# A decoder layer in float32 on eight cores: all four up strips of a group multiplied from split halves

## The chip, the cores and the metric

One Trainium2 chip, eight cores. Each core computes 64 of the 512 rows of the output with a program of its own data and the same instructions; nothing is exchanged. The metric is the device time in microseconds of the slowest core, lower is better.

## What is computed

One layer of a post-norm decoder, float32, 512 tokens of width 1024: self-attention of three kinds of heads, cross-attention into 256 memory tokens, and a gated MLP with a causal convolution of width 3. Each block is added to 1.189 times its input and normalised. The change is in the MLP:

```python
def conv_glu_ffn(x, w_up, conv_w, conv_b, w_down):
    u = x @ w_up                                   # 1024 x 5632
    u = lax.conv_general_dilated(u, conv_w, ...) + conv_b   # depthwise, width 3
    g, val = jnp.split(u, 2, axis=-1)
    return (jax.nn.gelu(g) * val) @ w_down         # 2816 x 1024
...
x = layer_norm(ALPHA * x + conv_glu_ffn(x, w_up[l], conv_w[l], conv_b[l], w_down[l]), ln3_g[l], ln3_b[l])
```

## The kernel before

All weights come as one stream of 130 strips (`UNITS`), each 128 partitions by 1024 float32, 512 KB. SyncE issues the loads in the order of the stream (L562); a strip goes to one of 21 slots (`ring`, `extra`, later the free halves of `prob_rows` and `forget_rows`), and its load waits until the strip that had the slot before is released.

A strip is multiplied in one of two ways. **Split:** ScalarE rounds it into a high part of type float32r (`round_strip`, L1137), VectorE subtracts that from the strip to get the low part (`split_low`, L1447), and TensorE makes three matmuls for each half strip of 512 columns: high input by high weight, high by low, low by high (L1065 in the MLP). The strip's slot is released as soon as the low part is made. There are eight pairs of part buffers, so that ScalarE and VectorE prepare strip n + 8 (of the split ones) when strip n has been used. **Raw:** TensorE multiplies the float32 strip itself with the float32 input `x1`, one matmul instruction a half strip (L1049 for the up strips, L1091 for the down strips). Nothing is prepared, and the slot is released when TensorE is done (`direct_used`).

The MLP is cut in 11 groups. Group i has four up strips (`UNIT_AT["up", 4*i + q]`, q from 0 to 3, the four quarters of the 1024 inputs), summed into one PSUM bank of 66 rows by 512 columns (256 gate, 256 value). ScalarE copies the bank out (`keep_up`, L1372), TensorE turns the copy (`turn_up`, four transposes, L1076), ScalarE and VectorE make the convolution (L1381, L1800, L1804), gelu (L1390) and the product (L1810), and three groups later TensorE multiplies the result with two raw down strips (`down_pair`, L1091). Of the four up strips the first (q = 0) is raw, the others are split (`NATIVE_QUARTERS`).

Every engine's order is written out by hand. TensorE in group i: q = 0, q = 1, `turn_up(i - 1)`, q = 2, q = 3, and from group 3 on a `down_pair`; in group 0 also eight transposes for the residual (L1109). ScalarE and VectorE go through a loop over the same groups, in which `round_ahead` and `split_ahead` prepare the strip eight split strips ahead of each split strip:

```python
            for i in range(GROUPS):
                round_ahead("up", 4 * i)
                if i >= 1:
                    first_taps(i - 1, 0)
                round_ahead("up", 4 * i + 1)
                if i >= 1:
                    first_taps(i - 1, 1)
                round_ahead("up", 4 * i + 2)
                keep_up(i)
```

After `keep_up(0)` ScalarE also copies the residual (L1412, which `turn_up(0)` and `turn_up(1)` wait for) and loads the table for gelu (L1414).

Before group 0 the second normalisation is finished: VectorE makes `x1` in four pairs of tiles (`gain_pair`, L1684), ScalarE rounds a pair to `in_hi` (`round_pair`, L1275), VectorE makes `in_lo` (`low_pair`, L1692). Quarter 0 is used raw in every group, so pair 0 has no high and low part here; the first matmul of the MLP waits for `x1` alone.

Of the kernel before, what the change touches and what calls it, by code (L numbers as in the profile page):

```python
# [43 lines left out]
NQ = OWN + HALO  # L44
# [3 lines left out]
KT = D // P  # L48
# [44 lines left out]
UNIT_AT = {unit: u for u, unit in enumerate(UNITS)}  # L93


NATIVE_QUARTERS = (0,)
NATIVE_QUERIES = (4, 6)
SPLIT_QUARTERS = [q for q in range(4) if q not in NATIVE_QUARTERS]


def is_native(kind, n):

    return kind == "down" or kind == "up" and n % 4 in NATIVE_QUARTERS or kind == "mq" and n in NATIVE_QUERIES


SPLIT_UNITS = [u for u, (kind, n) in enumerate(UNITS) if kind != "mk" and not is_native(kind, n)]
# [70 lines left out]
def place_units():  # L177

    free = [(-N_UNITS + s, s, None) for s in range(RING)]
    slot, before = [], []
    for u in range(N_UNITS):
        free.sort()
        _, s, b = free.pop(0)
        slot.append(s)
        before.append(b)

        free.append((released_at(u), s, u))
        if u == N_FIRST - 1:  # L190
            free += [(N_EARLY, RING + n, -1) for n in range(EXTRA)]
        if UNITS[u] == LATE_AFTER:
            free += [(UNIT_AT["mv", 3], RING + EXTRA + n, -2) for n in range(LATE_EXTRA)]
    return slot, before


SLOT, BEFORE = place_units()
LOADS = [sum(1 for v in range(u + 1) if SLOT[v] == SLOT[u]) for u in range(N_UNITS)]
# [70 lines left out]
UP_BANKS = [6, 7]  # L269
# [12 lines left out]
def build_layer(nc, stream, x_window, x_query, mem_rows, mem_cols, params, tables, last_norm, gate_sums, out):  # L282
# [5 lines left out]
    def sem(name):  # L288
        return ctx.enter_context(nc.semaphore(name))

    with ctx:
# [78 lines left out]
        x1 = tab_rows[:, 2 * SEQ:2 * SEQ + KT * NX].rearrange("p (k q) -> p k q", k=KT)  # L370
        fg = prob[0:FOX, :, :]

        ps = ctx.enter_context(nc.psum_tensor("ps", [P, 8, 512], F32))
# [25 lines left out]
        slot_loaded = [sem(f"slot_loaded{s}") for s in range(RING + EXTRA + LATE_EXTRA)]  # L399
# [19 lines left out]
        direct_used = sem("direct_used")  # L419
# [42 lines left out]
        ln_out = [sem(f"ln_out{n}") for n in range(2)]  # L462
# [29 lines left out]
        in_hi_done = [sem(f"in_hi_done{n}") for n in range(2)]  # L492
        in_lo_done = [sem(f"in_lo_done{n}") for n in range(2)]
# [16 lines left out]
        def slot(u):  # L510
            s = SLOT[u]
            if s < RING:
                return ring[:, s, :]
            if s < RING + EXTRA:
                return extra[:, s - RING, :]
            rows, half = divmod(s - RING - EXTRA, 2)
            return (prob_rows, forget_rows)[rows][:, half * STRIP:(half + 1) * STRIP]

        def part(hi, n):

            p = PART_AT[n]
            for first, high, low in [(SCORED_PARTS, w_hi_last, w_lo_last), (PARTS, w_hi_more, w_lo_more),
                                     (0, w_hi, w_lo)]:
                if p >= first:
                    return (high if hi else low)[:, p - first, :]
# [12 lines left out]
        def parts_wait(engine, n):  # L538

            by_vector = low_by_vector(n)  # L540
            count = sum(1 for m in range(n + 1) if low_by_vector(m) == by_vector)
            engine.wait_ge(part_lo_vec if by_vector else part_lo_pool, count)
# [97 lines left out]
        def _(pe):  # L640
# [74 lines left out]
            mm = pe.transpose(ps[0:NQ, 4, 0:FOX], fg[:, 2, Q0:SEQ], ident[0:FOX, 0:FOX])  # L715
# [183 lines left out]
            for k in range(KT):  # L899
                mm = pe.transpose(ps[0:NX, X1_BANKS[k // 4], (k % 4) * P:(k % 4 + 1) * P], x1[:, k, :], ident[:, :])  # L900
# [139 lines left out]

            def up_native(i, q):

                u = UNIT_AT["up", 4 * i + q]
                pe.wait_ge(slot_loaded[SLOT[u]], 16 * LOADS[u])
                for k in (2 * q, 2 * q + 1):
                    cs = slice((k % 2) * 512, (k % 2 + 1) * 512)
                    mm = pe.matmul(ps[0:NQ, UP_BANKS[i % 2], :], x1[:, k, 0:NQ], slot(u)[:, cs], start=(k == 0),  # L1049
                                   stop=(k == KT - 1))  # L1050
                mm.then_inc(direct_used, 1)

            def up(i, q):
                if is_native("up", q):
                    up_native(i, q)
                    return
                n = SPLIT_OF[UNIT_AT["up", 4 * i + q]]
                hi, lo = part(True, n), part(False, n)
                parts_wait(pe, n)
                for k in (2 * q, 2 * q + 1):  # L1060
                    cs = slice((k % 2) * 512, (k % 2 + 1) * 512)
                    for t, (x, w) in enumerate([(in_hi, hi), (in_hi, lo), (in_lo, hi)]):
                        if i == 0 and k == 2 * q and t == 2:
                            pe.wait_ge(in_lo_done[1], SPLIT_QUARTERS.index(q) + 1)
                        mm = pe.matmul(ps[0:NQ, UP_BANKS[i % 2], :], x[:, k, 0:NQ], w[:, cs],  # L1065
                                       start=(k == 0 and t == 0), stop=(k == KT - 1 and t == 2))
                mm.then_inc(split_used, 1)

            def turn_up(i):
                pe.wait_ge(up_evac, i + 1)  # L1070
                if i >= 2:
                    pe.wait_ge(value_conv, i - 1)
                if i < 2:
                    pe.wait_ge(res_evac, i + 1)
                for j in range(4):
                    mm = pe.transpose(ps[:, UP_T_BANKS[j // 2][i % 2], j % 2 * NQ:(j % 2 + 1) * NQ],  # L1076
                                      up_out[:, i % 2, j * P:(j + 1) * P], ident[0:NQ, 0:NQ])
                mm.then_inc(up_turned, 1)
# [16 lines left out]
            for i in range(GROUPS):  # L1095
                for q in range(4):
                    if q == 0 and i >= 2:
                        pe.wait_ge(up_evac, i - 1)
                    if i == 0 and q in NATIVE_QUARTERS:
                        pe.wait_ge(ln_out[1], q + 1)  # L1100
                    elif i == 0:
                        pe.wait_ge(in_hi_done[1], SPLIT_QUARTERS.index(q) + 1)
                    up(i, q)
                    if q == 1 and i >= 1:
                        turn_up(i - 1)
                if i == 0:

                    for k in range(KT):
                        mm = pe.transpose(ps[0:OWN, RES_BANKS[k // 4], (k % 4) * P:(k % 4 + 1) * P],  # L1109
                                          x1[:, k, HALO:NQ], ident[:, :])  # L1110
                    mm.then_inc(res_turned, 1)
                if i >= DOWN_LAG:
                    down_pair(2 * (i - DOWN_LAG), 0)
                    down_pair(2 * (i - DOWN_LAG), 1).then_inc(direct_used, 2)
# [9 lines left out]
        def _(act):  # L1124
# [147 lines left out]
            def round_pair(n, c):  # L1272

                act.wait_ge(ln_out[n], c + 1)
                act.activation(in_hi[:, 2 * c:2 * c + 2, 0:NQ], x1[:, 2 * c:2 * c + 2, 0:NQ], ACT.Copy)\  # L1275
                    .then_inc(in_hi_done[n], 1)
# [79 lines left out]
            for n in range(FIRST_UP, FIRST_UP + 5):  # L1356
                round_strip(n)
            find_rstd(1, NQ)
            for c in SPLIT_QUARTERS:
                round_pair(1, c)  # L1360
            for n in range(FIRST_UP + 5, FIRST_UP + LATE_PARTS):
                round_strip(n)
# [62 lines left out]
        def _(vec):  # L1425
# [250 lines left out]
            def gain_pair(n, c):  # L1676

                vec.wait_ge(ln_turned[n], c // 2 + 1)
                for k in (2 * c, 2 * c + 1):
                    src = ps[:, NORM_T_BANKS[c // 2], (k % 4) * NQ:(k % 4 + 1) * NQ]  # L1680
                    if n == 0:
                        ins = vec.tensor_scalar(x1[:, k, 0:NQ], src, col(COL_LN[0][0] + k), None, ALU.mult)
                    else:
                        ins = vec.tensor_scalar(x1[:, k, 0:NQ], src, col(COL_LN[1][0] + k), col(COL_LN[1][1] + k),  # L1684
                                                ALU.mult, ALU.add)
                ins.then_inc(ln_out[n], 1)

            def low_pair(n, c):

                ks = slice(2 * c, 2 * c + 2)  # L1690
                vec.wait_ge(in_hi_done[n], (c if n == 0 else SPLIT_QUARTERS.index(c)) + 1)
                vec.tensor_tensor(in_lo[:, ks, 0:NQ], x1[:, ks, 0:NQ], in_hi[:, ks, 0:NQ].bitcast(F32), ALU.subtract)\  # L1692
                   .then_inc(in_lo_done[n], 1)

# [86 lines left out]
            for h in range(2):  # L1781
                vec.tensor_scalar(y_rows[:, 512 * h:512 * (h + 1)], ps[0:NQ, MO_BANKS[h], :], mean_var[:, 0:1],
                                  rstd_col[:, :], ALU.subtract, ALU.mult).then_inc(ln_rows[1], 1)
            gain_pair(1, 0)
            for c in SPLIT_QUARTERS:
                gain_pair(1, c)
                low_pair(1, c)
            split_lows(FIRST_UP + 5, FIRST_UP + LATE_PARTS)
# [54 lines left out]
            for h in range(2):  # L1843
                cs = slice(512 * h, 512 * (h + 1))
# [11 lines left out]
            for h in range(2):  # L1856
                cs = slice(512 * h, 512 * (h + 1))
# [125 lines left out]
```

## Time and profile before

| | us |
|---|---|
| median of 3 runs | 341.11 (340.97 to 341.51) |
| the profiled execution | 341.4 |
| its span on the slowest core, core 6 | 339.6 |
| spans of the eight cores | 335.9 to 339.6 |
| TensorE busy | 319.8 (94%), 1703 matmul records |
| VectorE busy | 202.2 (60%) |
| ScalarE busy | 169.3 (50%) |
| DMA | 74.91 MB, mean 221 GB/s |

Times of rows are microseconds from the span's start on the core that the row is of, here core 6. "PE" is TensorE's matmuls, "DVE" VectorE, "ACT" ScalarE, "SPq" the DMA queue that SyncE feeds. A raw matmul instruction stands as two records. A row of the timeline merges equal instructions that follow each other; the second number is the time from the first start to the last end. Matmuls overlap in the pipeline, so a step is better read from one start to the next than from a duration. In brackets stands how long the engine had been idle, and what ended that.

### The profile page before, as it was taken

The numbers are of one execution on the slowest core, as the hardware profiler recorded it, in microseconds if no ns is written. First come the engines' busy times: TensorE is split into PE (matmuls) and PEld (weight loads), VectorE is DVE, ScalarE is ACT, GpSimd is POOL, SyncE is SP. The second block draws the span as 40 slices with busy tenths as digits, with TensorE's granted clock in tenths as the row PEclk, the third lists the DMA queues.
The fourth block names the chain that finished last, engine by engine and source line by source line (L and its number), as shares of the span: only waits on it lengthen the run. The fifth ranks groups of instructions, "written<-read, shape, count | busy, mean of one in ns | idle before, by whom it ended". The sixth has DMA issues, their size and how long they took to land.

```text
span 339.6 us, 4723 instructions; the slowest of 8 cores (335.9 to 339.6 us)
## 1 busy us (share of the span) xinstructions
PE 319.8 (94%) x1703; PEld 215.3 (63%) x1703; DVE 202.2 (60%) x420; ACT 169.3 (50%) x311; POOL 30.8 (9%) x23
## 2 busy tenths in 40 slices
PE   6899999999999999999899999899999999989990
PEld 5676778566676777656569999776555444434430
DVE  2741332858579357579723448778779666555246
ACT  3643231856364244486215557573698566543240
POOL 0029804180000000000000000000000000000000
PEclk9799999999999999999999999999999999999996
DMA  7999967495100031377999940999999999999001
GB/s 177 318 252 360 333 213 241 103 307 175 47 0 2 0 124 65 124 257 245 303 317 362 323 179 10 325 306 326 322 303 347 318 331 341 347 309 345 33 3 31
DMA packets 21094, 74.91 MB, mean 221 GB/s; under 512 B 2373, under 2 KB 2501, under 8 KB 20685
## 3 DMA queue, kind: packets, MB, share of 16 engines
q1 hardware_dynamic: 20618, 71.43, 64.6%
q10 hardware_dynamic: 453, 3.17, 3.2%
q8 instruction: 14, 0.23, 0.3%
q14 instruction: 9, 0.07, 0.1%
HBM read 74.32 MB, written 0.27 MB: 220 GB/s over the span
## 4 chain that ended last, share of the span: by engine, by line
PE 69%; DMA 14%; DVE 8%; SPq 3%; issue 2%; POOL 1%; ACT 1%; DVEq 0%; ACTq 0%
PE ps L689 12%; PE ps L732 12%; DMA prob_rows<-stream 10%; PE ps L671 9%; PE ps L1065 7%; DMA tab_rows<-tables 4%; PE ps L924 4%; PE ps L765 4%; PE ps L1049 3%; PE ps L1091 3%; PE ps L984 2%; DVE w_lo L1447 2%; PE ps L799 2%; PE ps L935 2%; PE ps L968 2%
## 5 line engine op out<-in xcount | busy, mean ns | idle before, releaser
L1137 ACT ACTIVATE w_hi<-ring 128x1024 fp32r<-128x1024 f32 x42 | 43.5, 1055 | 34.2 <-PE ps L671 13.0
L1447 DVE TENSOR_TENSOR w_lo<-ring,w_hi 128x1024 fp32r<-128x1024 f32 x33 | 40.7, 1257 | 9.1 <-ACT w_hi L1137 8.6
L671 PE MATMUL ps<-x_hi,w_hi 128*128 128x512 f32 x64 | 26.9, 420 | 3.6 <-DVE x_lo L1465 2.8
L1214 ACT ACTIVATE prob_rows<-prob_rows,neg_max 66x512 f32<-66x512 f32 x20 | 14.4, 722 | 23.1 <-DVE neg_max L1569 23.1
L689 PE MATMUL ps<-w_hi,x_hi 128*128 128x512 f32 x64 | 25.9, 405 | 0.0
L671 PE MATMUL ps<-x_hi,w_lo 128*128 128x512 f32 x64 | 25.8, 403 | 0.0
L671 PE MATMUL ps<-x_lo,w_hi 128*128 128x512 f32 x64 | 25.7, 402 | 0.0
L689 PE MATMUL ps<-w_lo,x_hi 128*128 128x512 f32 x64 | 25.0, 391 | 0.0
L689 PE MATMUL ps<-w_hi,x_lo 128*128 128x512 f32 x64 | 24.9, 390 | 0.0
L610 POOL TENSOR_TENSOR w_lo<-ring,w_hi 128x1024 fp32r<-128x1024 f32 x9 | 21.4, 2403 | 23.8 <-ACT w_hi L1137 23.8
L1381 ACT ACTIVATE bias_rows<-ps,cols 128x64 f32<-128x64 f32 x44 | 15.0, 402 | 16.1 <-PE ps L1076 16.1
L1498 DVE TENSOR_TENSOR k_lo<-ps,k_hi 128x512 fp32r<-128x512 f32 x8 | 5.5, 692 | 26.7 <-ACT k_hi L1143 26.7
L1569 DVE CUSTOM_DVE_ANT_0 prob_rows<-ps,bias_rows 66x512 f32<-66x512 f32 x20 | 13.4, 682 | 11.6 <-issue 11.3
L671 PEld LDWEIGHTS ps<-x_hi,w_hi 128*128 128x128 f32 x64 | 12.5, 195 | 10.7 <-issue 3.2
L1091 PE MATMUL ps<-ring,mem_q_flat 128*64 128x512 f32 x56 | 17.3, 602 | 0.0
L1800 DVE SCALAR_TENSOR_TENSOR bias_rows<-ps,cols,bias_rows 128x64 f32<-128x64 f32 x44 | 10.4, 277 | 10.7 <-ACT bias_rows L1381 10.7
L1447 DVE TENSOR_TENSOR w_lo_more<-ring,w_hi_more 128x1024 fp32r<-128x1024 f32 x11 | 13.3, 1220 | 4.7 <-ACT w_hi_more L1137 4.7
L1065 PE MATMUL ps<-w_hi,in_hi 128*66 128x512 f32 x34 | 16.0, 470 | 0.0
L1049 PE MATMUL ps<-ring,tab_rows 128*66 128x512 f32 x32 | 15.3, 602 | 0.0
L689 PEld LDWEIGHTS ps<-w_hi,x_hi 128*128 128x128 f32 x64 | 12.0, 188 | 5.3 <-issue 2.9
L1447 DVE TENSOR_TENSOR w_lo_last<-ring,w_hi_last 128x1024 fp32r<-128x1024 f32 x12 | 14.5, 1221 | 1.0 <-ACT w_hi_last L1137 1.0
L671 PEld LDWEIGHTS ps<-x_hi,w_lo 128*128 128x128 f32 x64 | 12.4, 194 | 2.8
(243 smaller groups left out, 718.5 us busy)
## 6 DMA issues: line engine op xcount, KB each, us to landing
ring<-stream SPq DMA_DIRECT2D x95, 512.0 KB, 11.8
extra<-stream SPq DMA_DIRECT2D x19, 512.0 KB, 14.8
prob_rows<-stream SPq DMA_DIRECT2D x8, 512.0 KB, 15.3
forget_rows<-stream SPq DMA_DIRECT2D x6, 512.0 KB, 15.9
x_raw<-x_window SPq DMA_DIRECT2D x8, 256.0 KB, 7.5
ring<-stream SPq DMA_DIRECT2D x4, 256.0 KB, 6.8
mem_t<-mem_cols ACTq DMA_DIRECT2D x1, 1024.0 KB, 11.7
mem_tok<-mem_rows ACTq DMA_DIRECT2D x1, 1024.0 KB, 16.1
```

Source lines behind the costliest of these rows:

```text
L610: pool.tensor_tensor(part(False, n), slot(u), part(True, n).bitcast(F32), ALU.subtract).then_inc(part_lo_pool, 1)
L671: mm = pe.matmul(ps[:, bank, :], w[:, rows], x[:, k, :], start=(k == 0 and t == 0), stop=(k == KT - 1 and t == 2))
L689: mm = pe.matmul(ps[:, tok, :], x[:, 2 * q + k, ts], w[:, cs], start=(q == 0 and k == 0 and t == 0), stop=(q == 3 and k == 1 and t == 2))
L732: mm = pe.matmul(ps[0:width, banks[h], :], x[:, n, 0:width], w[:, cs], start=(n == 0 and t == 0 and fresh), stop=(n == KT - 1 and t == 2))
L765: mm = pe.matmul(ps[0:NQ, S_BANK[m], :], q[rows, kt, :], k[rows, kt, :], start=(t == 0), stop=(t == 2))
L1049: mm = pe.matmul(ps[0:NQ, UP_BANKS[i % 2], :], x1[:, k, 0:NQ], slot(u)[:, cs], start=(k == 0), stop=(k == KT - 1))
L1065: mm = pe.matmul(ps[0:NQ, UP_BANKS[i % 2], :], x[:, k, 0:NQ], w[:, cs], start=(k == 0 and t == 0), stop=(k == KT - 1 and t == 2))
L1091: mm = pe.matmul(ps[OWN * j:OWN * (j + 1), DOWN_BANKS[h], :], gated[:, i + j, :], slot(u)[:, cs], start=(i == 0), stop=(i == FT - 2), skip ...
L1137: act.activation(part(True, n), slot(u), ACT.Copy).then_inc(part_hi, 1)
L1214: act.activation(row, row, ACT.Exp, bias=neg_max[:, m:m + 1], scale=-1.0, accum_out=den[:, m:m + 1]).then_inc(exp_done, 1)
L1381: ins = act.activation(conv[:, i % 2, j, :], ps[:, UP_T_BANKS[g][i % 2], j % 2 * NQ + HALO:(j % 2 + 1) * NQ], ACT.Identity, bias=col(COL_C ...
L1447: vec.tensor_tensor(part(False, n), slot(u), part(True, n).bitcast(F32), ALU.subtract)\
```

## The change

`NATIVE_QUARTERS` goes: `is_native` is true for the down strips and two strips of the memory queries alone, so all 44 up strips are split. The branch `up_native` is removed, pair 0 of the second normalisation gets its high and low part like the others, and the first strip waits for these.

```diff
-NATIVE_QUARTERS = (0,)
 NATIVE_QUERIES = (4, 6)
-SPLIT_QUARTERS = [q for q in range(4) if q not in NATIVE_QUARTERS]
...
-    return kind == "down" or kind == "up" and n % 4 in NATIVE_QUARTERS or kind == "mq" and n in NATIVE_QUERIES
+    return kind == "down" or kind == "mq" and n in NATIVE_QUERIES
...
-            def up_native(i, q):
-
-                u = UNIT_AT["up", 4 * i + q]
-                pe.wait_ge(slot_loaded[SLOT[u]], 16 * LOADS[u])
-                for k in (2 * q, 2 * q + 1):
-                    cs = slice((k % 2) * 512, (k % 2 + 1) * 512)
-                    mm = pe.matmul(ps[0:NQ, UP_BANKS[i % 2], :], x1[:, k, 0:NQ], slot(u)[:, cs], start=(k == 0),
-                                   stop=(k == KT - 1))
-                mm.then_inc(direct_used, 1)
...
-                if is_native("up", q):
-                    up_native(i, q)
-                    return
...
-                            pe.wait_ge(in_lo_done[1], SPLIT_QUARTERS.index(q) + 1)
+                            pe.wait_ge(in_lo_done[1], q + 1)
...
-                    if i == 0 and q in NATIVE_QUARTERS:
-                        pe.wait_ge(ln_out[1], q + 1)
-                    elif i == 0:
-                        pe.wait_ge(in_hi_done[1], SPLIT_QUARTERS.index(q) + 1)
+                    if i == 0:
+                        pe.wait_ge(in_hi_done[1], q + 1)
...
-            for c in SPLIT_QUARTERS:
+            for c in range(4):
                 round_pair(1, c)
...
-            gain_pair(1, 0)
-            for c in SPLIT_QUARTERS:
+            for c in range(4):
                 gain_pair(1, c)
                 low_pair(1, c)
```

The table of slots and parts is made from the same functions, so it moves too: eight split strips are now two groups, where they were two groups and two thirds. The first up strips (the five that are prepared before the normalisation, and the three behind it) are now strips 0 to 7 of the stream, where they were 1, 2, 3, 5, 6, 7, 9 and 10.

TensorE, a group from 3 on, before: the down strips (L1091), the raw strip (L1049), the first split strip and the four transposes.

```order
L1091 MATMUL ps<-ring,mem_q_flat 64x512 x4
L1049 MATMUL ps<-ring,tab_rows 66x512 x2
L1065 MATMUL ps<-w_hi_more,in_hi 66x512
L1065 MATMUL ps<-w_lo_more,in_hi 66x512
L1065 MATMUL ps<-w_hi_more,in_lo 66x512
L1065 MATMUL ps<-w_hi_more,in_hi 66x512
L1065 MATMUL ps<-w_lo_more,in_hi 66x512
L1065 MATMUL ps<-w_hi_more,in_lo 66x512
L1076 MATMUL ps<-ident,tab_rows 128x66 x4
```

The same place now (L1076 is the down strips, L1050 the split up strips):

```order
L1076 MATMUL ps<-ring,mem_q_flat 64x512 x4
L1050 MATMUL ps<-w_hi_more,in_hi 66x512
L1050 MATMUL ps<-w_lo_more,in_hi 66x512
L1050 MATMUL ps<-w_hi_more,in_lo 66x512
L1050 MATMUL ps<-w_hi_more,in_hi 66x512
L1050 MATMUL ps<-w_lo_more,in_hi 66x512
L1050 MATMUL ps<-w_hi_more,in_lo 66x512
```

Two raw matmuls have become six split ones, in every group.

ScalarE from the last two strips that it rounds ahead of `keep_up(0)` (L1372) to `keep_up(1)`, before; L1412 copies the residual, L1381 is the first tap:

```order
L1137 ACTIVATE w_hi<-extra 128x1024
L1137 ACTIVATE w_hi<-prob_rows 128x1024
L1372 ACTIVATE tab_rows<-ps,cols 66x512
L1412 ACTIVATE mem_t<-ps 64x512 x2
L1414 ACT_TABLE_LOAD
L1137 ACTIVATE w_hi<-prob_rows 128x1024
L1381 ACTIVATE bias_rows<-ps,cols 128x64 x2
L1137 ACTIVATE w_hi<-forget_rows 128x1024
L1381 ACTIVATE bias_rows<-ps,cols 128x64 x2
L1137 ACTIVATE w_hi_more<-ring 128x1024
L1372 ACTIVATE tab_rows<-ps,cols 66x512
```

The same place now (L1120 rounds a strip, L1355 is `keep_up`, L1395 the residual, L1364 the first tap):

```order
L1120 ACTIVATE w_hi<-extra 128x1024
L1120 ACTIVATE w_hi<-ring 128x1024 x2
L1355 ACTIVATE tab_rows<-ps,cols 66x512
L1395 ACTIVATE mem_t<-ps 64x512 x2
L1397 ACT_TABLE_LOAD
L1120 ACTIVATE w_hi<-extra 128x1024
L1120 ACTIVATE w_hi_more<-ring 128x1024
L1364 ACTIVATE bias_rows<-ps,cols 128x64 x2
L1120 ACTIVATE w_hi_last<-prob_rows 128x1024
L1364 ACTIVATE bias_rows<-ps,cols 128x64 x2
L1120 ACTIVATE w_hi_last<-prob_rows 128x1024
L1355 ACTIVATE tab_rows<-ps,cols 66x512
```

One more strip is rounded ahead of `keep_up(0)`, and two more ahead of `keep_up(1)`.

VectorE, one group in the middle, before (L1447 a low part, L1800 and L1804 the taps, L1810 the product):

```order
L1447 TENSOR_TENSOR w_lo_more<-ring,w_hi_more 128x1024
L1800 SCALAR_TENSOR_TENSOR bias_rows<-ps,cols,bias_rows 128x64 x2
L1804 SCALAR_TENSOR_TENSOR bias_rows<-ps,cols,bias_rows 128x64 x2
L1447 TENSOR_TENSOR w_lo_last<-extra,w_hi_last 128x1024
L1800 SCALAR_TENSOR_TENSOR bias_rows<-ps,cols,bias_rows 128x64 x2
L1804 SCALAR_TENSOR_TENSOR bias_rows<-ps,cols,bias_rows 128x64 x2
L1447 TENSOR_TENSOR w_lo_last<-ring,w_hi_last 128x1024
L1810 TENSOR_TENSOR mem_q_flat<-bias_rows 128x128
```

And now (L1430 a low part, L1782 and L1786 the taps, L1792 the product):

```order
L1430 TENSOR_TENSOR w_lo_more<-ring,w_hi_more 128x1024
L1430 TENSOR_TENSOR w_lo_last<-ring,w_hi_last 128x1024
L1782 SCALAR_TENSOR_TENSOR bias_rows<-ps,cols,bias_rows 128x64 x2
L1786 SCALAR_TENSOR_TENSOR bias_rows<-ps,cols,bias_rows 128x64 x2
L1430 TENSOR_TENSOR w_lo_last<-ring,w_hi_last 128x1024
L1782 SCALAR_TENSOR_TENSOR bias_rows<-ps,cols,bias_rows 128x64 x2
L1786 SCALAR_TENSOR_TENSOR bias_rows<-ps,cols,bias_rows 128x64 x2
L1430 TENSOR_TENSOR w_lo_more<-extra,w_hi_more 128x1024
L1792 TENSOR_TENSOR mem_q_flat<-bias_rows 128x128
```

There is a fourth low part in the group, at its head.

## Rows read from the trace of the kernel before

**Rows 1.** Spans and granted TensorE clock of three of the eight cores

```profile
core 2: 337.7 us, clock 0.992
core 5: 339.4 us, clock 0.993
core 6: 339.6 us, clock 0.987
```

**Rows 2.** Stretches: length, busy of PE, PEld, DVE, ACT, POOL, clock, DMA share, GB/s

```profile
251.20:257.30 6.10, 6.10 (x27) 3.25 (x26) 5.78 (x14) 6.10 (x13) 0.00 (x0) 1.00 1.02 400
273.00:281.00 8.00, 8.00 (x36) 3.67 (x34) 5.33 (x12) 4.83 (x9) 0.00 (x0) 1.00 1.00 339
...
308.00:316.00 8.00, 8.00 (x36) 3.68 (x34) 2.72 (x13) 2.26 (x7) 0.00 (x0) 1.00 0.85 311
316.00:324.40 8.40, 8.40 (x36) 3.68 (x34) 1.92 (x9) 2.18 (x6) 0.00 (x0) 1.00 0.00 0
```

**Rows 3.** The chain that ended last, in order of time: start, us, what

```profile
251.35 1.72 PE ps L1049 x4
253.07 1.39 PE ps L1065 x6
254.45 0.24 PE ps L1076 x4
...
284.42 16.95 DMA prob_rows<-stream
...
302.36 0.68 ACT tab_rows L1372
...
303.08 0.46 PE ps L1076 x4
303.54 2.78 PE ps L1065 x12
306.32 1.87 PE ps L1091 x8
308.19 1.86 PE ps L1049 x4
```

**Rows 4.** Timeline, TensorE: the raw strips that open groups 7 to 9

```profile
289.81 1.93 PE L1049 MATMUL ps<-ring,tab_rows 128*66 128x512 f32 x4
...
298.65 1.93 PE L1049 MATMUL ps<-ring,tab_rows 128*66 128x512 f32 x4
...
308.12 1.93 PE L1049 MATMUL ps<-ring,tab_rows 128*66 128x512 f32 x4
```

**Rows 5.** Timeline: ScalarE waits for a strip, TensorE for ScalarE's copy

```profile
301.40 1.06 ACT L1137 ACTIVATE w_hi_last<-prob_rows 128x1024 fp32r<-128x1024 f32 x1 [4.57 <-DMA prob_rows<-stream]
...
303.08 0.46 PE L1076 MATMUL ps<-ident,tab_rows 66*128 66x66 f32 x4 [1.10 <-ACT tab_rows L1372]
```

**Rows 6.** Timeline: the entry into group 0

```profile
238.25 1.93 PE L1049 MATMUL ps<-ring,tab_rows 128*66 128x512 f32 x4
...
241.12 0.31 ACT L1275 ACTIVATE in_hi<-tab_rows 128x132 fp32r<-128x132 f32 x1 [0.88 <-DVE tab_rows L1684]
```

**Rows 7.** Timeline: ScalarE in groups 0 and 1, TensorE's start of group 1

```profile
245.05 1.88 PE L1049 MATMUL ps<-ring,tab_rows 128*66 128x512 f32 x4
...
245.13 1.04 ACT L1137 ACTIVATE w_hi<-prob_rows 128x1024 fp32r<-128x1024 f32 x1
246.08 0.66 ACT L1372 ACTIVATE tab_rows<-ps,cols 66x512 f32<-66x512 f32 x1
246.65 1.06 ACT L1412 ACTIVATE mem_t<-ps 64x512 f32<-64x512 f32 x2
...
249.98 0.69 ACT L1381 ACTIVATE bias_rows<-ps,cols 128x64 f32<-128x64 f32 x2
...
253.03 0.69 ACT L1372 ACTIVATE tab_rows<-ps,cols 66x512 f32<-66x512 f32 x1
```

**Rows 8.** Timeline, VectorE, a low part

```profile
283.17 1.23 DVE L1447 TENSOR_TENSOR w_lo<-prob_rows,w_hi 128x1024 fp32r<-128x1024 f32 x1 [2.29 <-ACT w_hi L1137]
```

More of the change, by code:

```diff
@@ L1690, in low_pair @@
                 ks = slice(2 * c, 2 * c + 2)
-                vec.wait_ge(in_hi_done[n], (c if n == 0 else SPLIT_QUARTERS.index(c)) + 1)
+                vec.wait_ge(in_hi_done[n], c + 1)
                 vec.tensor_tensor(in_lo[:, ks, 0:NQ], x1[:, ks, 0:NQ], in_hi[:, ks, 0:NQ].bitcast(F32), ALU.subtract)\
```

## The prediction

> **What bounds the kernel now.** I read the spans of the cores first. Cores 5 and 6 end last, at 339.4 and 339.6 us, two microseconds behind core 2, with the clock within 0.6% of it [rows 1]; so something other than the clock holds these two. Then the stretches of core 6 in the MLP: TensorE is busy for the whole of each at the full clock, the DMA engines are at a share of about 1.00 until 308 us and at 0.00 from 316 us on, VectorE has 5.33 of 8.00 us and ScalarE 4.83 of 8.00 in a middle group, but ScalarE has 6.10 of 6.10 us in group 1 to 2 [rows 2]. Three resources are close to each other here, and TensorE sets the pace. The chain of waits says the same: it runs on TensorE's rows, with one long piece of another kind, a DMA that ends at 301.4 us, behind which it goes on through ScalarE's copy of a bank, L1372, to the transposes, L1076 [rows 3].
>
> One group of TensorE is a sum of pieces of the chain: raw strip 1.72, split strip 1.39, transposes 0.24, two more split strips 2.78, which makes 6.13 us without down strips; with them (1.87, four raw matmuls) the raw strip that follows costs 1.86, and the group 1.86 + 1.39 + 0.25 + 2.78 + 1.87 = 8.15 us [rows 3]. Groups 7 and 8 are longer: 298.65 - 289.81 = 8.84 and 308.12 - 298.65 = 9.47 us [rows 4], 0.69 and 1.32 us over. The reason for the second is in the rows: ScalarE stands 4.57 us for the landing of a strip that it prepares ahead, its copy of the finished bank is queued behind that, and TensorE stands 1.10 us for the copy [rows 5]. These 2.0 us are what cores 5 and 6 have over the others.
>
> **The change, part by part.** The sum is made against the profiled execution, 341.4 us (339.6 of span), 0.3 us over the median of 341.11.
>
> *A strip on TensorE.* Eleven raw strips become split ones. In groups 0 to 2 a raw strip takes 1.72 us and a split one 1.39 [rows 3]: 3 x 0.33 = 1.0 us off. In groups 3 to 10 the raw strip follows the down strips and takes 1.86: 8 x 0.47 = 3.8 us off at most. No row shows a split strip behind down strips; if the extra 0.14 us belongs to whatever comes behind these, it is 8 x 0.33 = 2.6. So between 3.6 and 4.8 us; I take the middle, **-4.2**. The Trainium skill says in "FP8 and Floating Point Precision", section "TensorE Precision Notes", that a true float32 matmul takes four passes through the array. By that rule two raw matmuls are eight passes against six of the split strip, an estimate of 8 x 0.232 = 1.85 us for the strip and 5.1 us for eleven; the rows agree with it behind down strips (1.86) and are 0.13 us under it elsewhere (1.72).
>
> *The entry.* The first matmul starts at 238.25 us, when the first pair of `x1` is there [rows 6]. Now it also needs ScalarE's rounding of the pair, 0.31 us [rows 6], and the hand-over: **+0.35**. The low part of the pair comes as long again later, before the third matmul wants it, two steps of 0.23 us on. A fourth pair delays the end of VectorE's and ScalarE's normalisation work by 0.65 us; that counts in the next part.
>
> *ScalarE in groups 0 and 1.* ScalarE has no idle time here [rows 2], and one rounded strip takes 246.08 - 245.13 = 0.95 us of its queue [rows 7]. `keep_up(0)` starts at 246.08 and the residual's two copies at 246.65, the first done about 0.53 later [rows 7]; `turn_up(0)` waits for both. With the fourth pair (0.65) and one more strip (0.95) the first residual copy is done at 246.65 + 0.53 + 1.60 = 248.8. TensorE wants it after two strips of group 1, which starts about where it did, 245.05 [rows 7] (0.35 later, 0.33 saved): 245.05 + 2 x 1.39 = 247.8. It waits **+1.0**. `keep_up(1)` starts at 253.03 and takes 0.69 [rows 7]; with 0.65 and two more strips it ends at 253.03 + 0.69 + 0.65 + 1.90 = 256.3. TensorE, after its wait, does 0.24 + 2.78 of group 1 and 2.78 of group 2 and is there at 254.6: **+1.6**, rounded with the hand-over. For `keep_up(2)` ScalarE needs four roundings of 0.95, two pairs of taps of at most 0.69 [rows 7] and the copy, 0.57 from start to start: 3.80 + 1.38 + 0.57 = 5.8 us a group. TensorE needs 4 x 1.39 + 0.24 = 5.8 as well; they arrive together at about 262. From group 3 on TensorE's group is 7.7 us and ScalarE is ahead for good. Both waits together are 2.6 us. With an added strip at its full length of 1.04 instead of 0.95, and 0.3 us at the third copy, it is 3.2; if the fourth pair delays nothing, it is 1.6.
>
> *VectorE.* A middle group has 5.33 us of it in 8.00 [rows 2], and a fourth low part adds 1.23 [rows 8]: 6.6 us of 7.7. Nothing waits, but its cover is thin. In groups 1 and 2, which are 5.8 us long, it falls some 0.8 us a group behind; its work is for strips two groups ahead, which covers that.
>
> *DMA and SyncE's queue.* The bytes stay. The slot of a raw up strip was released by TensorE in its group; now the low part releases it two groups ahead, but the other three are released two groups ahead instead of two and two thirds. The loads of the second half therefore wait for about the same groups as now. A strip lands 16 to 17 us after its issue [rows 3], which is ten strips in flight, so a load may be issued some microseconds later without an idle DMA engine: nothing.
>
> *The late strip.* What goes for cores 5 and 6 is their 2.0 us, **-2.0**: the strip that ScalarE stood for ahead of `keep_up(7)`, the second of the last group, is eight split strips ahead, and that is now in group 8 instead of group 7. ScalarE asks for it 6 us later in its order, TensorE runs at most 3 us earlier, and the strip lands at 301.4 as before [rows 5].
>
> Sum: -4.2 + 0.35 + 2.6 - 2.0 = -3.3, which is 338.1 us for an execution like the profiled one, and 338.0 as the median.
>
> **The rivals.** *The DMA stays the bound.* For it: a share of 1.00 in every stretch until 308 us [rows 2], and six strips of 0.52 MB a group at 339 GB/s are 9.3 us of DMA against 7.7 of TensorE, so the stock in the slots shrinks from group to group. Against it: the last strip has landed by 316 us and its matmuls come ten microseconds later. If the wait behind the strip that lands at 301.4 stays, only groups 8 to 10 behind it gain, 3 x 0.40 us: 340.2. The Trainium skill speaks for this rival in "DMA: Bandwidth & Descriptors", section "Where 436 GB/s comes from": loads from HBM are bound at about 358 GB/s a core. By that figure six strips would be 8.8 us, an estimate, still over TensorE's group; the trace agrees that about 340 is all that this stage gets.
>
> *No wait in ScalarE's queue.* If the copies of groups 0 and 1 come in time after all, for which only the 0.6 us that `keep_up(1)` has to spare now speak, that is 341.4 - 4.2 + 0.35 - 2.0 = 335.5.
>
> *Strips cost the same.* Some of the 0.33 us a strip may be how the two kinds overlap at their borders and not what they cost. Then the waits and the late strip nearly cancel: 341.3.
>
> *VectorE becomes the bound, and the kernel slower.* The place is every group from 3 on: low parts, taps and product must be made for ScalarE's gelu and for the parts of two groups ahead. The price is eight times what VectorE's group is over 8.15 us, because the groups then take its time: +0.35 + 2.6 - 1.0 - 2.0 is -0.05, so it decides from 8.15 on. The rows give 6.6, and with waits between the engines in each group it could be more; at 8.4 us the kernel takes 341.4 - 0.05 + 2.0 = 343.3.
>
> That the change does not do what it says is excluded by the order of the instructions: six matmuls for two, one rounding and one low part more a group.
>
> **How the numbers follow.** Forecast 0.62; DMA 0.13; no wait 0.10; same cost 0.08; VectorE 0.07. Predicted is the first, 338.0. Its own bounds are -4.8 with waits of 1.6 (336.6) and -3.6 with 3.2 and half of the late strip (340.2). The range of 336.2 to 340.4 takes in the DMA rival and leaves out VectorE, the same cost and most of no wait. A measurement of this kernel can tell about 0.2%, 0.7 us, from no change: faster is below 340.4, which holds the forecast, no wait and two thirds of DMA: 0.81. Same is 0.10, slower 0.09.
>
> **What would show it.** In the changed profile: a split strip behind down strips of 1.4 to 1.5 us and groups of 7.7 to 7.8 from group 3 on; two waits of TensorE at its transposes, now L1061, for the copies of groups 0 and 1, of about 1.0 and 1.6 us, and none behind a strip that lands late; spans of the cores closer together, since only two of them had the late strip; VectorE near 6.6 us a group. It is wrong if TensorE stands in each group from 3 on, if a DMA is again in the chain near 300 us, or if the waits at the entry come to more than 3.2 us.

## The result: less than half of the forecast's gain, and the profile after

Nineteen timed runs of each kernel, taken in turn: 341.45 us before, 339.82 us after (medians), a ratio of 0.9961 with a 95% interval of 0.9947 to 0.9976. The ratio is of the fast runs: one slow run of each kernel (383.47 us before, 376.21 us after) is left out of it. By the ratio the changed kernel is faster by 0.4%, 1.3 us, and the medians lie 1.6 us apart; 3.3 us were forecast. The profiled execution of the changed kernel took 339.58 us, its slowest core was core 7. Spans and clocks of two cores, as in [rows 1]:

```profile
core 6: 335.8 us, clock 0.987
core 7: 337.4 us, clock 0.985
```

The spans now lie between 335.7 and 337.4 us. The chain that ended last on core 7, in order of time (start, us, what; L1050 a split up strip's matmuls, L1061 the transposes, L1076 the down strips), answers to [rows 3]:

```profile
256.75 0.04 issue
256.79 0.46 PE ps L1061 x4
257.25 5.58 PE ps L1050 x24
262.83 0.25 PE ps L1061 x4
263.08 2.78 PE ps L1050 x12
265.86 1.87 PE ps L1076 x8
267.73 2.93 PE ps L1050 x12
270.65 0.25 PE ps L1061 x4
270.90 2.77 PE ps L1050 x12
```

A group from 3 on is 2.93 + 0.25 + 2.78 + 1.87 = 7.83 us, where it was 8.15 [rows 3]. No DMA is left in this stage. Two strips behind the down strips take 2.93 us, two others 2.78: the extra 0.15 us stayed when the raw strip went. The transposes that follow a wait take 0.46 us here, the others 0.25. Ahead of 256.75 the chain runs on ScalarE from 242.5 us on. TensorE's timeline on core 7 shows the three places where it stands:

```profile
239.04 0.44 PE L1050 MATMUL ps<-w_hi,in_hi 128*66 128x512 f32 x1 [0.39 <-ACT in_hi L1258]
...
249.44 0.43 PE L1061 MATMUL ps<-ident,tab_rows 66*128 66x66 f32 x4 [0.95 <-ACT mem_t L1395]
...
256.79 0.46 PE L1061 MATMUL ps<-ident,tab_rows 66*128 66x66 f32 x4 [1.33 <-ACT tab_rows L1355]
```

The first matmul waits for the rounded pair of inputs, the transposes in group 1 for the residual's copy, those in group 2 for the copy of bank 1. ScalarE's timeline has the cause, and answers to [rows 7]; there is no bracket on any of these rows, so it never stood still:

```profile
245.31 1.04 ACT L1120 ACTIVATE w_hi<-extra 128x1024 fp32r<-128x1024 f32 x1
246.25 1.99 ACT L1120 ACTIVATE w_hi<-ring 128x1024 fp32r<-128x1024 f32 x2
248.15 0.67 ACT L1355 ACTIVATE tab_rows<-ps,cols 66x512 f32<-66x512 f32 x1
248.72 1.06 ACT L1395 ACTIVATE mem_t<-ps 64x512 f32<-64x512 f32 x2
249.80 1.28 ACT L1397 ACT_TABLE_LOAD   x1
...
256.06 0.68 ACT L1355 ACTIVATE tab_rows<-ps,cols 66x512 f32<-66x512 f32 x1
```

Four stretches of core 7 (columns as in [rows 2]): ScalarE is busy throughout the entry, VectorE is busy for the whole 8.00 us from 264 us on and for 7.26 of 7.90 us in the next stretch, and the DMA engines are idle from 316 us on, as before.

```profile
252.50:258.30 5.80, 4.47 (x23) 2.55 (x22) 5.67 (x12) 5.80 (x11) 0.00 (x0) 1.00 1.05 396
...
264.00:272.00 8.00, 8.00 (x39) 4.03 (x37) 8.00 (x19) 7.42 (x14) 0.00 (x0) 1.00 1.01 329
...
275.50:283.40 7.90, 7.90 (x39) 4.00 (x38) 7.26 (x15) 6.03 (x11) 0.00 (x0) 1.00 1.01 333
...
316.00:324.40 8.40, 8.40 (x43) 4.01 (x43) 2.62 (x13) 3.47 (x10) 0.00 (x0) 1.00 0.01 2
```

One measure is used for all kernels below: the **stage**, from the start of the first matmul of the MLP to the start of the last group's transposes, on each core of a profile. Before it is 324.41 - 238.25 = 86.2 us on core 6 and 84.1 on the three cores without a late strip, 84.6 to 85.5 on the other four; after it is 83.3 to 83.4 us on all eight. The 0.4 us ahead of the first matmul lie outside of it.

### The profile page after: what moved, and what is told of

The parts are those of the page before. It is cut to its first block, busy times and chain, and to the rows that moved or that the text cites. A ratio compares the mean times of both kernels' runs of the same rounds, so it can differ in the third digit from the quotient of the medians.

```text
span 337.4 us, 4813 instructions; the slowest of 8 cores (335.7 to 337.4 us)
## 1 busy us (share of the span) xinstructions
PE 315.7 (94%) x1725; PEld 217.6 (65%) x1725; DVE 214.8 (64%) x432; ACT 179.9 (53%) x323; POOL 30.3 (9%) x23
## 4 chain that ended last, share of the span: by engine, by line
PE 80%; DVE 8%; ACT 4%; DMA 3%; issue 3%; SPq 1%; DVEq 0%; ACTq 0%
PE ps L1050 14%; PE ps L669 13%; PE ps L687 12%; PE ps L730 12%; PE ps L1076 6%; PE ps L922 4%; PE ps L763 4%; DMA x_raw<-x_window 3%; PE ps L982 2%; PE ps L797 2%; PE ps L933 2%; PE ps L966 2%; PE ps L778 2%; DVE w_lo L1430 1%; PE ps L644 1%
## 5 line engine op out<-in xcount | busy, mean ns | idle before, releaser
L1120 ACT ACTIVATE w_hi<-ring 128x1024 fp32r<-128x1024 f32 x54 | 56.1, 1056 | 36.0 <-PE ps L669 11.9
L1430 DVE TENSOR_TENSOR w_lo<-ring,w_hi 128x1024 fp32r<-128x1024 f32 x45 | 55.1, 1248 | 11.2 <-ACT w_hi L1120 10.7
L1364 ACT ACTIVATE bias_rows<-ps,cols 128x64 f32<-128x64 f32 x44 | 15.1, 405 | 11.4 <-PE ps L1061 11.4
L1050 PE MATMUL ps<-w_hi,in_hi 128*66 128x512 f32 x48 | 19.4, 404 | 0.4 <-ACT in_hi L1258 0.4
L1050 PE MATMUL ps<-w_hi,in_lo 128*66 128x512 f32 x48 | 18.9, 393 | 0.0
L1050 PE MATMUL ps<-w_lo,in_hi 128*66 128x512 f32 x48 | 18.9, 393 | 0.0
L1430 DVE TENSOR_TENSOR w_lo_more<-ring,w_hi_more 128x1024 fp32r<-128x1024 f32 x14 | 17.0, 1220 | 2.2 <-ACT w_hi_more L1120 2.2
L1430 DVE TENSOR_TENSOR w_lo_last<-ring,w_hi_last 128x1024 fp32r<-128x1024 f32 x12 | 14.6, 1222 | 1.7 <-ACT w_hi_last L1120 1.7
L1782 DVE SCALAR_TENSOR_TENSOR bias_rows<-ps,cols,bias_rows 128x64 f32<-128x64 f32 x44 | 10.4, 281 | 8.1 <-ACT bias_rows L1364 8.1
L1076 PE MATMUL ps<-ring,mem_q_flat 128*64 128x512 f32 x40 | 15.4, 603 | 0.0
```

The lines of the kernel that those rows point to most:

```text
L1076: mm = pe.matmul(ps[OWN * j:OWN * (j + 1), DOWN_BANKS[h], :], gated[:, i + j, :], slot(u)[:, cs], start=(i == 0), stop=(i == FT - 2), skip ...
L1120: act.activation(part(True, n), slot(u), ACT.Copy).then_inc(part_hi, 1)
L1364: ins = act.activation(conv[:, i % 2, j, :], ps[:, UP_T_BANKS[g][i % 2], j % 2 * NQ + HALO:(j % 2 + 1) * NQ], ACT.Identity, bias=col(COL_C ...
L1430: vec.tensor_tensor(part(False, n), slot(u), part(True, n).bitcast(F32), ALU.subtract)\
```

## The experiments

Ratios are to the kernel before on the same chip, from five rounds where an interval stands. The rows come from two sessions, in which the kernel before had medians of 340.87 us (rows 1, 2, 3 and 7) and 341.22 us (the others), so rows are compared by their ratios and stages and not by their medians.

| kernel | median us | ratio, 95% interval | stage, us |
|---|---|---|---|
| changed kernel again | 340.43 | 0.9983, 0.9961 to 1.0006 | 83.3 to 83.4 |
| raw in groups 0 and 1 alone | 337.22 | 0.9897, 0.9870 to 0.9923 | 81.3 |
| copies first in groups 0 and 1 | 341.02 | 1.0008, 0.9986 to 1.0031 | 83.3, on three cores 84.8 |
| copies first in groups 0 to 3 | 337.06 | 0.9899, 0.9862 to 0.9936 | 80.6 to 80.7 |
| the same, table loaded early | 336.69 | 0.9871, 0.9845 to 0.9896 | 80.6 |
| split in groups 0 to 2 alone | 341.96 | 1.0025, 1.0005 to 1.0044 | 85.9 to 86.0 |
| before, copy ahead of the late strip | 340.13 | 0.9981, 0.9960 to 1.0003 | 84.1 to 84.2 |
| before, third strip raw | 340.29, one run | | 84.2 |

**Raw strips at the entry alone.**

```diff
-    return kind == "down" or kind == "up" and n % 4 in NATIVE_QUARTERS or ...
+    return kind == "down" or kind == "up" and n % 4 == 0 and n < 8 or ...
...
-SPLIT_QUARTERS = [q for q in range(4) if q not in NATIVE_QUARTERS]
+SPLIT_QUARTERS = [1, 2, 3, 0]
...
-                if is_native("up", q):
+                if is_native("up", 4 * i + q):
...
+                    elif i == 2 and q == 0:
+                        pe.wait_ge(in_lo_done[1], 4)
...
```

> The first up strip of groups 0 and 1 raw as in the kernel before, all four split from group 2 on; pair 0 is rounded behind the other three. Theory (what the change saves is about 0.33 us a group, and 2.7 us of it are paid back at the entry, in ScalarE's queue): the two waits of TensorE at its transposes in groups 1 and 2 are under 0.3 us together, the first matmul starts as early as before, groups from 3 on stay at 7.82 us, and from the first matmul of the MLP to the last transposes an undisturbed core takes 81 to 81.5 us (before 84.1, changed kernel 83.3). Time 337.7 to 338.5, ratio to before 0.989 to 0.992. Rival (ScalarE is too slow for four roundings a group wherever it starts): the waits move to groups 3 and 4, stage 83 us, ratio 0.996.

Stage (81.3 us) and ratio came as expected; the median of 337.22 us is 0.5 under the range given for it. Who waited for whom on TensorE, from the end of the normalisation on, on its slowest core:

```profile
PE ps L853 <- DVE bias_rows L1784: 0.7, 2, 0.4
```

That is the normalisation itself; nothing in the MLP waits. Nine split strips in place of raw ones shorten the stage by 84.1 - 81.3 = 2.8 us, 0.31 us each: the steady part of the change keeps its worth, and what ate it stood in the first two groups.

**The entry alone.** The complement: four split strips in groups 0 to 2, the first one raw from group 3 on.

```diff
-NATIVE_QUARTERS = (0,)
+NATIVE_QUARTERS = ()
...
-    return kind == "down" or kind == "up" and n % 4 in NATIVE_QUARTERS or ...
+    return kind == "down" or kind == "up" and n % 4 == 0 and n >= 12 or ...
...
-                if is_native("up", q):
+                if is_native("up", 4 * i + q):
...
```

> The other half of the change: all four up strips split in groups 0 to 2 alone, the first one raw from group 3 on. Theory: the entry's waits come as in the changed kernel (0.4 at the first matmul, 1.0 and about 1.3 at the transposes), 3 x 0.33 us are saved, groups from 3 on take 8.14 us: stage 84.1 + 2.7 - 1.0 = 85.8 us, ratio 1.002 to 1.006, unless strips that land late show again. Rival (the waits at the entry come from the parts' two-group lookahead of all later groups): under 1 us of waits, ratio 0.998.

The stage came out at 85.9 to 86.0, the ratio at 1.0025, and the waits were those of the changed kernel:

```profile
PE ps L1076 <- ACT tab_rows L1372: 1.3, 1, 1.3
PE ps L1076 <- ACT mem_t L1412: 1.0, 1, 1.0
PE ps L1065 <- ACT in_hi L1275: 0.4, 1, 0.4
```

So the entry alone makes the kernel slower, and the two halves of the change have opposite signs. The size is less sure than the sign: 1.8 us of stage and 0.4 us at the first matmul, less the 0.6 us of a late strip that no core of this kernel shows, would be 1.6 us, and the ratio gives 0.9 with an interval of 0.2 to 1.5.

**The order in ScalarE's queue.** All strips split, with ScalarE's first taps and copies ahead of its roundings in groups 0 and 1, and VectorE's taps ahead of its low parts:

```diff
+COPY_FIRST = 2
...
-                round_ahead("up", 4 * i)
+                if i >= COPY_FIRST:
+                    round_ahead("up", 4 * i)
...
                 keep_up(i)
...
+                if i < COPY_FIRST:
+                    for q in range(3):
+                        round_ahead("up", 4 * i + q)
```

> The changed kernel, with ScalarE's copies of the banks of groups 0 and 1 (and the first taps) ahead of the strips that it rounds in these groups, and VectorE's order to match. Theory (the waits are a matter of what stands ahead of the copies in ScalarE's queue): the waits of 1.0 and 1.3 us go, the 0.4 us of the first matmul stay, the stage takes 81 to 81.3 us, time 337.2 to 338.2, ratio 0.987 to 0.991. Rival (ScalarE's total work of groups 0 to 2 is the bound): TensorE waits as long for a low part in group 2 or 3 instead, stage 83 us, ratio 0.996.

This missed: ratio 1.0008. The waits at the first two copies went, and one of 2.4 us came at the third, where the old order starts again with three roundings ahead of the copy. The rival's stage of 83 us came by that, though not its wait for a low part. Three of the eight cores (2, 4 and 6) lost another 1.6 us behind it. Core 6 of that kernel, TensorE's timeline and the chain, and then two stretches of core 6 and one of core 5, which stood as long:

```profile
263.52 0.61 PE L1062 MATMUL ps<-ident,tab_rows 66*128 66x66 f32 x4 [2.39 <-ACT tab_rows L1356]
```

```profile
263.52 0.61 PE ps L1062 x4
264.13 4.19 PE ps L1051 x12
268.33 1.87 PE ps L1077 x8
```

```profile
261.00:263.50 2.50, 0.13 (x1) 0.00 (x0) 2.50 (x5) 2.50 (x6) 0.00 (x0) 1.00 1.03 354
263.50:266.00 2.50, 2.48 (x9) 1.56 (x10) 2.50 (x10) 2.50 (x5) 0.00 (x0) 0.53 0.99 308
```

```profile
262.50:265.00 2.50, 2.50 (x14) 1.65 (x15) 2.50 (x9) 2.50 (x5) 0.00 (x0) 1.00 0.99 313
```

The same twelve matmuls take 4.19 us on core 6, where the granted clock was 0.53 in the mean of the stretch, so for nearly all of it at the lower of TensorE's two levels (1.2 and 2.4 GHz), and 2.8 us where the clock stayed at 1.00.

The next kernel sets `COPY_FIRST = 4` and nothing else.

> All up strips split, and ScalarE's copies and first taps ahead of the roundings in groups 0 to 3 instead of 0 and 1. The run with groups 0 and 1 alone moved the wait to the copy of group 2 (2.4 us), where the old order began again. Theory now (the entry is short of ScalarE time as a whole, and the order decides only how much of the shortage TensorE sees; the roundings have two groups of slack, the copies none): part of the wait goes, 0.5 to 1.3 us of it stay, stage 81.5 to 82.3 us, ratio 0.991 to 0.994. Rival (the shortage cannot be moved to where it costs nothing): 2.4 us again, at a copy or as a wait for a low part, ratio 0.998 to 1.002.

It did better than expected: no wait is left in the MLP but the one for the first pair, on its slowest core

```profile
PE ps L1051 <- ACT in_hi L1259: 0.4, 1, 0.4
```

and ScalarE's copies, on the same core, start at 245.15 and 253.06 us, where core 7 of the changed kernel had 248.15 and 256.06. The last row ends ScalarE's first idle time after 242.3 us:

```profile
245.15 0.67 ACT L1356 ACTIVATE tab_rows<-ps,cols 66x512 f32<-66x512 f32 x1
...
253.06 0.68 ACT L1356 ACTIVATE tab_rows<-ps,cols 66x512 f32<-66x512 f32 x1
...
275.73 0.31 ACT L1374 ACTIVATE bias_rows<-bias_rows 128x128 f32<-128x128 f32 x1 [0.97 <-DVE bias_rows L1793]
```

ScalarE does the same work. It works for 33 us without a gap and TensorE waits for none of it, so its time is not too short; the order alone made TensorE wait. (VectorE's order was changed along with ScalarE's, and neither was tried alone; the two waits that went were both for ScalarE's copies.) Against the changed kernel the stage is 83.35 - 80.65 = 2.7 us shorter, which is what the two waits cost in all: 2.3 us of idle time, the rest mostly in the slower transposes behind them.

The last of this row moves the table for gelu out of group 0 as well:

```diff
             find_rstd(1, NQ)
+            act.preload_act_table_set("gelu_apprx_tanh_and_others")
...
-                    act.preload_act_table_set("gelu_apprx_tanh_and_others")
```

> The same, and ScalarE's load of the table for gelu (1.28 us) right behind the second normalisation's exponential, where ScalarE stands idle for 2.6 us, instead of in group 0. If ScalarE's time at the entry is what is short, 1.28 us less of it remove what wait is left: no wait of TensorE at the transposes or for parts, stage 81.0 us (84.1 - 11 x 0.33 + 0.4 at the first matmul, 0.3 less than with raw strips in groups 0 and 1), ratio 0.987 to 0.991. If it is something else (low parts on VectorE), the time is that of the kernel with the table load in its old place.

The premise had fallen with the run before, and the stage is the same 80.6 us. The medians differ by 0.4 us, inside the intervals. These two are 1.0 and 1.3% under the kernel before, and have the shortest stages of the study. The kernel with raw strips at the entry alone, with its ratio of 0.9897, can't be told from the first of them by time; its stage is 0.7 us longer, of which it has 0.4 back at the first matmul.

**The late strip.** The kernel before, with only the copy moved ahead of the strip that may land late:

```diff
-                round_ahead("up", 4 * i + 2)
+                if i < 3:
+                    round_ahead("up", 4 * i + 2)
                 keep_up(i)
+                if i >= 3:
+                    round_ahead("up", 4 * i + 2)
```

> The kernel before, every first up strip raw, but from group 3 on ScalarE's copy of the finished bank stands ahead of the strip that may land late. It measures the late strip alone. Theory (it holds up two or three of eight cores by 0.5 to 2 us, and in the median of the slowest core it is worth about 0.5 us): no wait at the transposes of groups 6 to 8 on any core, stage 84.1 us on all eight, ratio 0.997 to 0.9995. Rival (the late strip is worth its full 2.0 us, and the rest of the change costs time): ratio 0.994.

The stage is 84.1 to 84.2 us on all eight cores, the ratio 0.9981, about 0.6 us; the interval ends at 1.0003, so the gain is likely and not shown. How large the wait is in other executions was then asked of the kernel before itself, profiled twice more:

> The kernel before once more, for a second profile: how often and how much does the late strip hold up a core? In the first profile the MLP stage (first matmul to last transposes) took 84.1 us on three cores and 84.6, 84.7, 85.1, 85.5 and 86.2 on five. If the late strip belongs to every execution: again several cores 0.5 us or more over 84.1, the slowest by about 2. If it is a matter of the execution: fewer cores, or smaller amounts. In the second case the 2.0 us of the forecast's sum were one execution's and not the median's.

> The same, a third profile of the kernel before, with the same two cases.

In each of the two, two of the eight cores were held up, with stages of 84.6 to 84.8 us against 84.1 to 84.2. On the slowest core of each profile, what TensorE waited for between 262 and 325 us, the third profile first:

```profile
PE ps L1076 <- ACT tab_rows L1372: 0.2, 1, 0.2
```

```profile
PE ps L1076 <- ACT tab_rows L1372: 0.3, 1, 0.3
```

So 2.0 us on one core are much for this kernel. Both executions were faster than the kernel's median in that session (340.32 and 341.00 us against 341.22), so these two profiles alone may show less than is usual; the ratio above, which compares medians, allows 1.4 us at most.

**Which strip owns the extra 0.14 us.** The kernel before, with the third strip of a group raw instead of the first.

```diff
-NATIVE_QUARTERS = (0,)
+NATIVE_QUARTERS = (2,)
```

> The kernel before with the third up strip of a group raw instead of the first, so that a split strip follows the down strips and the raw one follows a split one. Theory (the 0.14 us behind down strips belong to the place, not to the raw strip): a group from 3 on still takes 8.14 us, the raw strip 1.72 and the split strip behind the down strips 1.53. Rival (they belong to raw behind raw): the group takes 8.00 us.

Its chain (L1049 the raw strip, L1065 split ones, L1091 the down strips):

```profile
272.42 1.87 PE ps L1091 x8
274.29 2.93 PE ps L1065 x12
277.21 0.24 PE ps L1076 x4
277.46 1.72 PE ps L1049 x4
279.18 1.39 PE ps L1065 x6
```

Two split strips behind the down strips take 2.93, the raw one elsewhere 1.72, and the group is 8.15 us as before, not the 8.00 of the rival. The 0.15 us go with the place.

**The changed kernel again**, in the session of three of the runs above.

> The changed kernel itself, on the same chip as the other three, so that they can be compared with it. Every theory: ratio 0.995 to 0.998, stage 83.3 us on all cores, waits of 1.0 and 1.3 us at the transposes of groups 1 and 2.

Stage and waits are those of the first profile. The ratio of 0.9983 is a little above the range expected, and its interval, 0.9961 to 1.0006, holds both the 0.9961 of the first comparison and no change.

## Why the prediction was wrong in size

*TensorE's strips: the term was mis-sized.* I took 4.2 us from a range of 3.6 to 4.8. It is 3.6 by the pieces, the low end: the third-strip run and the 2.93 us in the changed kernel show that a raw strip costs 1.72 us itself, 0.33 more than a split one, and that the rest belongs to the place. (By the stage of the kernel with copies first, 80.65 against 84.1, it is 3.5.) So the split strip behind the down strips takes 1.54 us and the group 7.83, both just over what was to show the forecast, 1.4 to 1.5 and 7.7 to 7.8. By the rule of four passes (the Trainium skill, "FP8 and Floating Point Precision", section "TensorE Precision Notes") I had 1.85 us and saw it agree with the 1.86 behind the down strips. That agreement was chance, 0.14 us of it come with the place; the measured strip is 0.13 us under the estimate.

*The entry: right in mechanism and in place, a little off in size.* Forecast were 0.35, 1.0 and 1.6 us, measured idle times are 0.39, 0.95 and 1.33. The two at the transposes cost 2.7 us in all, with the slower transposes behind them, against 2.6. What the prediction did not see is that they were optional: ScalarE's roundings have two groups of slack, its copies none.

*The late strip: the step that failed.* I read 2.0 us from one core of one execution and put them into the sum for the median. Even for that execution it was too much. Its stages show the late strip on five cores and not on two, and on core 5 it was 1.4 us; without it core 5 would have ended at 339.4 - 1.4 = 338.0 us and the slowest core only 1.6 us earlier than it did. On the slowest cores of two further profiles it held TensorE up by 0.2 and 0.3 us of idle time, 0.5 to 0.6 us of stage, and taking it away by itself gave 0.6 us, with an interval from 1.4 us down to nothing. The term of 2.0 us is thus about 0.6, and this is about two thirds of the forecast's error. The mechanism held: the wait is on no core of the changed kernel.

*VectorE, DMA and SyncE's queue: nobody waited.* VectorE was full for 8 us behind the entry, where it makes up its arrears, had 7.26 of 7.90 us in the stretch from 275.5 us on and 6.44 of 7.80 in the groups after that, against a forecast of 6.6 a group; the DMA engines finish at 316 us as before, and no strip is waited for. For the DMA rival I let about 340 GB/s be all that this stage gets; [rows 2] also has 400 GB/s, from 251 to 257 us. None of the rivals came. The sum with the measured terms is -3.6 + 0.4 + 2.7 - 0.6 = -1.1 us, against -1.3 in the first comparison. The predicted 338.0 us was too low by 1.8, inside its range of 336.2 to 340.4, but the forecast gain is two and a half times the measured one.

*Slips in the arithmetic.* With strips that cost the same the terms give 341.4 + 0.35 + 2.6 - 2.0 = 342.4 and not 341.3: that rival is a slower kernel, and its 0.08 belonged there. 3.3 us off the median of 341.11 are 337.8, not 338.0, and the upper bound, 341.4 - 3.6 + 0.35 + 3.2 - 1.0, is 340.4 and not 340.2. None of these decided the outcome.

## What to carry to other kernels

When work is moved to an engine that also hands results over, look at its order and not only at its load: put the copy that another engine waits for ahead of preparations that have slack. Here the same instructions in another order turned a gain of 0.2 to 0.4% into one of 1.0%. A wait whose length differs from core to core in one profile may be longer than usual in that execution, and taking it from the slowest core gains only what the next slowest leaves; take it into the range, and profile the old kernel again before it goes into the sum.

## What the runs showed of the hardware

A wait of TensorE can cost more than its length: in the kernel with copies first in groups 0 and 1, three of eight cores were granted half the clock for a while behind 2.38 to 2.47 us of standing still, and on core 6 the next twelve matmuls took 4.19 us instead of 2.8. On the other five cores waits of 2.38 to 2.46 us left the clock at 1.00, and the waits of up to 1.3 us in the changed kernel did so on all eight. The first strip behind the down strips (four matmuls whose input is 64 columns wide) took 0.15 us longer than others, whether raw (1.86 against 1.72 us) or split (1.54 against 1.39); why was not tried.
